# Latent attention: weighted values with one column a query, and rotary parts of two heads turned at once

## The diff under test

The exponentials are divided by their row sums before they are turned, so that the values, not the probabilities, are the stationary operand and the result comes out with one column a query, which is the layout that the projection reads. It is split into high and low parts head by head. The sixteen turns behind the last head are gone, and two units of `pb0` are multiplied inside the ten steps. The rotated query parts of two neighbouring heads lie side by side in 128 columns and are turned together; the shared key part is written twice side by side and turned into two tiles, each with zeros in one half of the rows, so that the rotary product runs over 128 rows. The loads of `wo0` are issued ahead of a wait of SyncE.

```diff
-MLA_FILL = [1] * 6 + [0, 1, 1, 0]
+MLA_FILL = [1] * (HEADS + 2)
...
# SyncE
+            load("wo0")
             sp.wait_ge(ada_done, 2 * DK)
...
-            load("wo0")
             load("wo1")
...
# ScalarE
-            for g in range(4):
-                b = bank_of(f"mr{g}")
-                turned_copy(f"mr{g}", [(qr_t[2 * g + a], b[0:ROPE, a * S:(a + 1) * S], scale) for a in range(2)])
-            turned_copy("kr", [(kr_t, bank_of("kr")[0:ROPE, 0:S], 1.0)])
+            for g in range(2):
+                turned_copy(f"mr{g}", [(va[0][:, g * W:(g + 1) * W], bank_of(f"mr{g}"), scale)])
+            turned_copy("kr", [(kr_t[a][a * ROPE:(a + 1) * ROPE, :], bank_of("kr")[a * ROPE:(a + 1) * ROPE, 0:S], 1.0)
+                               for a in range(2)])
...
-            for g in range(4):
-                turned_hi(f"ob.{g}", a_hi, 2 * g, 2)
+                if i >= 2:
+                    turned_hi(f"mo{i - 2}", ob_hi, i - 2, 1)
...
# VectorE
+            def rows_normalised(n):
+                dve.wait_ge(expd, n + 1)
+                k = 4 * (n % 2)
+                step(dve.reciprocal(st("rinv", k, 4)[:, 0:4:2], st("rsum", k, 4)[:, 0:4:2]))
+                for t, c in ((0, slice(0, P)), (1, slice(P, SC_W))):
+                    p = probs[:, n % 2, 0, c]
+                    i = dve.tensor_scalar(p, p, st("rinv", k + 2 * t, 1), None, ALU.mult)
+                i.then_inc(mixed, 1)
...
-                    rotate1(v.rearrange("p h (a n) -> p h a n", a=2), t, HEADS)
+                    rotate1(v.rearrange("p h (a n) -> p h a n", a=2), t, HEADS,
+                            q_roped[t].rearrange("p (h a n) -> p h a n", h=HEADS, a=2))
+                    k = lat[:, t, QR + KVR:C_W]
+                    step(dve.tensor_copy(k_roped[t].rearrange("p (a n) -> p a n", a=2),
+                                         bass.AP(k.tensor, k.offset, [k.ap[0], [0, 2], [1, ROPE]])))
...
+            for a in range(2):
+                dve.memset(kr_t[a][(1 - a) * ROPE:(2 - a) * ROPE, :], 0.0).then_inc(halves_clear, 1)
...
-                    row_sums(HEADS + i - 1)
+                    rows_normalised(HEADS + i - 1)
                 fill(MLA_FILL[i])
                 if i >= 2:
-                    head_scaled(f"mo{i - 2}", HEADS + i - 2, lambda t: head_out[:, t, i - 2, :], P)
-            for g in range(4):
-                turned_lo(f"ob.{g}", a_hi, a_lo, 2 * g, 2)
+                    turned_lo(f"mo{i - 2}", ob_hi, ob_lo, i - 2, 1)
...
# TensorE
+                if name == "pb0":
+                    pairs_freed(f"mo{2 * part + 1}")
...
+            def weigh_columns(name, p, v):
+                b = turn_bank(name)
+                pe.matmul(b[:, 0:S], v[0], p[:, 0:S], start=True, stop=False)
+                pe.matmul(b[:, P:S], v[1], p[:, S:S + P], start=False, stop=True).then_inc(turned, 1)
...
-            for g in range(4):
-                turn_all(f"mr{g}", [qh[t][:, 2 * g + a, NOPE:MLA_QK] for a in range(2) for t in range(NT)])
-            turn_all("kr", [lat[:, t, QR + KVR:C_W] for t in range(NT)])
+            for g in range(2):
+                b = turn_bank(f"mr{g}")
+                for n in range(4):
+                    i = pe.transpose(b[:, n * P:(n + 1) * P], col(q_roped[n % 2], 2 * g + n // 2), ident)
+                i.then_inc(turned, 1)
+            b = turn_bank("kr")
+            for t in range(NT):
+                i = pe.transpose(b[:, t * P:(t + 1) * P], k_roped[t], ident)
+            i.then_inc(turned, 1)
+            pe.wait_ge(halves_clear, 2)
...
-                        m = pe.matmul(b[:, c], qr_t[i][:, qt], kr_t[:, keys], start=False, stop=True)
+                        m = pe.matmul(b[:, c], qr_t[i // 2][:, qt], kr_t[i % 2][:, keys], start=False, stop=True)
...
-                    pe.wait_ge(expd, HEADS + i)
+                    pe.wait_ge(mixed, HEADS + i)
                     turn_probs(f"mp{i - 1}", probs[:, (i - 1) % 2, 0, :])
...
-                    weigh(f"mo{h}", probs_t[:, h % 2, :], [kvb[t][:, 2 * P * h + P:2 * P * (h + 1)] for t in range(NT)],
-                          P)
-            pe.wait_ge(freed["dve"], TURNS["mo7"][2])
-            turn_rows("ob", lambda t, k: head_out[:, t, k, :])
+                    weigh_columns(f"mo{h}", probs_t[:, h % 2, :],
+                                  [kvb[t][:, 2 * P * h + P:2 * P * (h + 1)] for t in range(NT)])
             fill(0, "pb0")
```

More of the change, by code:

```diff
@@ L181, in plan_turns @@
     order += [(f"oa.{g}", "dve") for g in range(4)]
-    order += [(f"mr{g}", "act") for g in range(4)]
+    order += [(f"mr{g}", "act") for g in range(2)]
     order += [("kr", "act")]
@@ L191, in plan_turns @@
             order.append((f"mo{h - 2}", "dve"))
-    order += [(f"ob.{g}", "dve") for g in range(4)]
     order += [(f"mg.{g}", "dve") for g in range(4)]
@@ L397, in two_blocks @@
         head_out = qk_t[:, :, 0:S].rearrange("p h (t d) -> p t h d", t=NT)
+        ob_hi, ob_lo = (arena_r[:, at1:at2].rearrange("p (h n) -> p h n", h=HEADS)[:, :, a * S:(a + 1) * S]
+                        for a in range(2))
         kvb = [qkv[:, t, 0:2 * D] for t in range(NT)]
         va = [qkv[:, t, 2 * D:3 * D] for t in range(NT)]
-        kr_t = mix[0:ROPE, 0:S]
-        qr_t = [va[h // 4][0:ROPE, (h % 4) * S:(h % 4 + 1) * S] for h in range(HEADS)]
+        kr_t = [va[1][:, a * S:(a + 1) * S] for a in range(2)]
+        q_roped = [lat[:, t, 0:W] for t in range(NT)]
+        k_roped = [lat[:, t, W:W + 2 * ROPE] for t in range(NT)]
+        qr_t = [va[0][:, g * S:(g + 1) * S] for g in range(HEADS // 2)]
         gate1 = mod[:, 2 * D:6 * D].rearrange("p (t n) -> p t n", t=NT)
@@ L551, in two_blocks @@
         roped = sem("rotations_ready")
+        halves_clear = sem("other_halves_of_shared_keys_cleared")
         scored = sem("attention_scores_ready")
@@ L798, in _, with rotate @@
             sp.wait_ge(stored, 16 * NT)
-        def rotate(engine, step, temp, v, cos, sin, nsin, groups):
+        def rotate(engine, step, temp, v, cos, sin, nsin, groups, out=None):
             def over(table, *dims):
@@ L809, in rotate @@
             step(engine.tensor_tensor(by_sin[:, :, 1, :], v[:, :, 0, :], over(sin, groups), ALU.mult))
-            step(engine.tensor_tensor(v, by_cos, by_sin, ALU.add))
+            step(engine.tensor_tensor(v if out is None else out, by_cos, by_sin, ALU.add))
         @block.gpsimd
@@ L1660, in wait_norm, with rotate1 @@
                 dve.wait_ge(rstd_ready, jobs[name][0] + 1)
-            def rotate1(v, t, groups):
-                rotate(dve, step, tmp, v, trig[:, 0, t, :], trig[:, 1, t, :], trig[:, 2, t, :], groups)
+            def rotate1(v, t, groups, out=None):
+                rotate(dve, step, tmp, v, trig[:, 0, t, :], trig[:, 1, t, :], trig[:, 2, t, :], groups, out)
             def row_maxima(n, comps):
@@ L2382, in left @@
                 kind = name.rstrip("0123456789")
+                if kind == "pb":
+                    return ob_hi, ob_lo, 0
                 if kind in ("uq", "ukv", "do"):
@@ L2385, in left @@
                 return a_hi, a_lo, 0
-            pair_of = {"pa0": "oa", "pb0": "ob", "ro0": "re", "do0": "de"}
+            pair_of = {"pa0": "oa", "ro0": "re", "do0": "de"}
             def product_unit(name, part, shift=0, first=None, tokens=(0, 1)):
```

## What the kernel has to compute

```python
cq = rms_norm(cq, q_a_norm[l])
qb = split_heads(cq @ w_uq[l], MLA_HEADS)                  # 8 heads, 128 + 64 columns
qb_nope = qb[..., :MLA_NOPE_DIM]
qb_rope = rope(qb[..., MLA_NOPE_DIM:], positions)
ckv = rms_norm(ckv, kv_a_norm[l])
kv = split_heads(ckv @ w_ukv[l], MLA_HEADS)                # 8 heads, 128 + 128 columns
kb_nope = kv[..., :MLA_NOPE_DIM]
vb = kv[..., MLA_NOPE_DIM:]
kb_rope = rope(k_rope[:, None, :, :], positions)           # one key part, shared by all heads
...
ob = chunk_causal_attention(qb_full, kb_full, vb, MLA_QK_DIM ** -0.5)
y_b = merge_heads(ob) @ w_proj_b[l]
```

## Where the time went without the edit

| what | value |
|---|---|
| median of three runs | 1019.03 us (1018.87 to 1022.45) |
| the profiled execution: its own time, its span | 1020.9 us, 1019.2 us |
| TensorE products busy | 942.7 us, 92% of the span |
| TensorE weight loads busy | 750.4 us, 74% |
| VectorE busy | 682.1 us, 67% |
| ScalarE busy | 523.9 us, 51% |
| GpSimd busy | 247.2 us, 24% |
| traffic | 199.47 MB, 196 GB/s on average |

### One profiled run, no edit

The page is one execution under the profiler, slowest core; times in us unless marked ns, Lnnn a source line. Parts: engine busy times, 40 slices in busy tenths (PEclk is TensorE's granted clock), DMA queues, the critical chain, the costliest instruction groups (busy, mean ns, idle before and its releaser), DMA issues. The chain is left out here.

```text
span 1019.2 us, 12711 instructions
## 1 busy us (share of the span) xinstructions
PE 942.7 (92%) x4374; PEld 750.4 (74%) x4374; DVE 682.1 (67%) x925; ACT 523.9 (51%) x815; POOL 247.2 (24%) x228
## 2 busy tenths in 40 slices
PE   4998999889999999999989998997989889999995
PEld 3887776667777788888768886685777668877784
DVE  3868477835666578787765443797557775686983
ACT  3656566654444534344455446545334465675661
POOL 3586036599411011110019000023100100000001
PEclk9999999999999999999999999999899999999998
DMA  8646836555454888998627655353235084897961
GB/s 272 186 137 200 273 127 197 164 165 165 137 170 150 289 284 298 324 305 297 201 66 223 190 191 166 101 155 103 77 130 171 18 286 165 279 340 248 311 225 42
DMA packets 116149, 199.47 MB, mean 196 GB/s; under 512 B 6361, under 2 KB 63761, under 8 KB 115841
## 3 DMA queue, kind: packets, MB, share of 16 engines
q1 hardware_dynamic: 110192, 177.00, 53.4%
q0 software_dynamic: 5904, 21.78, 6.5%
HBM read 197.70 MB, written 2.62 MB: 197 GB/s over the span
## 5 line engine op out<-in xcount | busy, mean ns | idle before, releaser
L1518 DVE TENSOR_TENSOR w_lo<-raw,w_hi 128x1024 fp32r<-128x1024 f32 x220 | 286.4, 1314 | 145.5 <-ACT w_hi L982 142.7
L2370 PE MATMUL lin<-w_hi,a_hi 128*128 128x512 f32 (+2 forms) x760 | 305.5, 402 | 18.0 <-DVE w_lo L1518 6.2
L2372 PE MATMUL lin<-w_hi,a_lo 128*128 128x512 f32 (+2 forms) x760 | 297.3, 391 | 0.0
L982 ACT ACTIVATE w_hi<-raw 128x1024 fp32r<-128x1024 f32 x220 | 229.5, 1058 | 122.6 <-PE lin L2372 116.6
L2371 PE MATMUL lin<-w_lo,a_hi 128*128 128x512 f32 (+2 forms) x736 | 287.3, 390 | 0.0
L2370 PEld LDWEIGHTS lin<-w_hi,a_hi 128*128 128x128 f32 x760 | 146.0, 192 | 56.1 <-issue 16.9
L2372 PEld LDWEIGHTS lin<-w_hi,a_lo 128*128 128x128 f32 x760 | 145.7, 192 | 30.7
L2371 PEld LDWEIGHTS lin<-w_lo,a_hi 128*128 128x128 f32 x736 | 141.3, 192 | 26.2
L854 POOL TENSOR_SCALAR stat<-stat 128x2 f32<-128x2 f32 (+1 forms) x31 | 10.3, 334 | 506.2 <-ACT idk_t L1095 447.2
L2475 PE MATMUL turn<-cst,arena 128*128 128x128 f32 (+1 forms) x264 | 40.7, 293 | 24.4 <-DMA cst<-in_constants_dram 7.9
L2475 PEld LDWEIGHTS turn<-cst,arena 128*128 128x128 f32 (+1 forms) x264 | 30.4, 145 | 36.7 <-DMA cst<-in_constants_dram 7.9
(11 more groups left out here) (419 smaller groups left out, 1572.2 us busy)
## 6 DMA issues: line engine op xcount, KB each, us to landing
raw<-in_w_in_dram SPq DMA_DIRECT2D x76, 512.0 KB, 4.4
arena<-in_w_ada_dram POOLq DMA_DIRECT2D x32, 512.0 KB, 5.7
raw<-in_w_ffn_gate_dram SPq DMA_DIRECT2D x22, 512.0 KB, 5.1
raw<-in_w_ffn_up_dram SPq DMA_DIRECT2D x22, 512.0 KB, 5.9
raw<-in_w_ffn_down_dram SPq DMA_DIRECT2D x22, 512.0 KB, 4.3
rows<-in_w_ada_dram SPq DMA_DIRECT2D x16, 512.0 KB, 3.9
raw<-in_w_o_dram SPq DMA_DIRECT2D x16, 512.0 KB, 4.6
raw<-in_w_gate_dram SPq DMA_DIRECT2D x16, 512.0 KB, 4.0
```

The source lines that it names most:

```text
L982: act.activation(w_hi[:, s, :], raw[:, s, :], ACT.Copy).then_inc(hi_ready, 1)
L1518: dve.tensor_tensor(w_lo[:, s, :], raw[:, s, :], w_hi[:, s, :].bitcast(F32), ALU.subtract)\
L2370: pe.matmul(dst, l_hi, r_hi, start=start, stop=False)
L2372: return pe.matmul(dst, l_lo, r_hi, start=False, stop=stop)
```

## Measured

New time over old: 0.9928, so faster.

| what | before | changed |
|---|---|---|
| first comparison, median | 1019.41 us (4 runs) | 1013.36 us (1013.20 to 1013.72, 4 runs) |
| ratio to before, 95% interval | | 0.9928, 0.9913 to 0.9943 |
| second comparison, median | 1020.46 us (17 runs) | 1013.05 us (1011.28 to 1015.68, 6 runs) |
| ratio to before, 95% interval | | 0.9923, 0.9907 to 0.9939 |
| the profiled execution: its own time, its span | 1020.9 us, 1019.2 us | 1013.72 us, 1012.1 us |

A forecast was written before the change was run, and what follows sets the result against it. The prediction took TensorE to bound the kernel between 205 and 268 us, with slack on VectorE and ScalarE. Savings of 2.0, 5.2 and 4.5 us summed to 11.7 us, giving 1007.5 us, between 1003.0 and 1013.0 us.

The forecast's parts named there:

- fewer rotary turns: Rotary turns ahead of the scores: ten turns into three banks take about 2.2 us instead of 4.15 us, 2.0 us saved.
- scores over 128 rows: Latent attention's scores: a head's four products take 1.3 us instead of 1.98 us, 5.2 us saved over eight heads.
- the sixteen turns that fall away behind the last head: Tail before the output projection: turns with two waits disappear, two projection units fill the last steps, 4.5 us saved.
- each step's weight unit covers the scaling on VectorE: Weighting steps: normalising adds about 1 us of VectorE work per head, covered by a weight unit of 2.7 us.
- The other side: Later stages: weight queue or GpSimd's 5.3 us per piece sets the pace, TensorE waits; about 1020 us; within 0.5%: 0.11.

## Looking back

### Why the prediction got the direction and the places right, and the size wrong

The prediction said 1007.5 us (1003 to 1013 us) from three terms on TensorE, 11.7 us in all: 2.0 us from fewer rotary turns, 5.2 us from scores over 128 rows, 4.5 us from the sixteen turns that fall away behind the last head. Measured: 1013.36 us beside 1019.41 us, by the ratio of 0.9928 (0.9913 to 0.9943) a gain of 7.3 us; in a second comparison 7.9 us. The median lies 0.4 us above the upper bound; on the 1019.03 us that were known of the kernel before, the ratio gives 1011.7 us, inside it. The gain is about two thirds of the one forecast.

**The main cause of the gain is that the rotary score products run over 128 rows instead of 64.** A head's four score products took 1.98 us and take 1.13 us, 6.9 us over eight heads. With only this undone, the rotary product reading its 64 rows again, a head's scores took 1.98 us again and the kernel 1021.06 us beside 1021.15 us of the kernel before: nothing was left of the gain, within about 1.9 us. It is not the whole cause: with the rotary part alone, and the old weighting with its sixteen turns put back, the kernel gained 3.7 us (1.9 to 5.4 us). Before, the weights of the 64-row product were loaded only as it started, at 214.79 us, after 0.33 us of idle issue time; over 128 rows they are loaded 0.22 us ahead, under the running product. The Trainium skill, TensorEngine Tiling (Array Packing), section Tiling Modes, says that a change of tiling mode, not just of the tile, drains TensorE; the trace agrees, with 0.62 us from start to start where equal modes take 0.43 us.

**The sizes, term by term, in the first trace of each kernel.** Scores: 6.9 us, not 5.2 us; the prediction priced four products at 1.3 us, and they start to start took 1.13 us. Rotary turns: 4.15 us became 2.70 us, but the queries' turns behind them took 0.3 us more, so 1.1 us, not 2.0 us. The steps other than scores and projection units, with the tail: 5.0 us, near the 4.5 us. With 0.3 us lost ahead of the rotary turns that is 12.7 us. That it comes so near the 11.7 us is partly luck: one term was too small, another too large, and they nearly cancel.

**The first step that failed: that the projection's units would cost the same wherever they run.** The sum had no term for them. Sixteen units took 45.1 us before and 47.1 us after, start to start, 2.0 us more. About 0.6 us is pushed onto them by the faster scores: the first product behind each head's scores takes 0.42 us instead of 0.34 us to the next start. About 0.6 us lies in the units of the last two heads, where the next turn came late (the second step). Most of the rest is in the six units behind the last head, whose products start 0.234 us apart instead of 0.227 us, at full granted clock in both; why stays open. So the gain of the stretch, from the first turn ahead of the rotary part to the first turn behind the projection, was 10.7 us (87.31 to 76.63 us). In the second trace of the changed kernel the same stretch took 77.97 us, a gain of 9.3 us.

**The second: that each step's weight unit covers the scaling on VectorE.** For the last two heads it doesn't always. Scaling two probability tiles takes 0.55 us at best, but they lie in SBUF, and GpSimd works there at the same time on the second block's modulation. The lines of GpSimd, VectorE and TensorE at the last head, in the second trace of the changed kernel:

```profile
254.60 2.37 POOL L907 TENSOR_TENSOR mod<-mod,rows 128x1024 f32<-128x1024 f32 x1
255.50 1.81 DVE L1701 TENSOR_SCALAR probs<-probs,stat 128x128 f32<-128x128 f32 x2
257.14 3.94 POOL L906 TENSOR_SCALAR rows<-rows,c_col 128x1024 f32<-128x1024 f32 x1 [0.17 <-POOL mod L907]
257.37 0.55 PE L2496 MATMUL turn<-cst,probs 128*128 128x128 f32 x3 [1.47 <-DVE probs L1701]
```

and at the head before it, in the first:

```profile
250.66 2.41 POOL L907 TENSOR_TENSOR mod<-mod,rows 128x1024 f32<-128x1024 f32 x1
251.46 1.95 DVE L1701 TENSOR_SCALAR probs<-probs,stat 128x128 f32<-128x128 f32 x2
253.24 3.94 POOL L906 TENSOR_SCALAR rows<-rows,c_col 128x1024 f32<-128x1024 f32 x1 [0.17 <-POOL mod L907]
253.47 0.55 PE L2496 MATMUL turn<-cst,probs 128*128 128x128 f32 x3 [0.26 <-DVE probs L1701]
```

GpSimd's operation ends at 256.97 us and the scaling at 257.31 us; in the first trace at 253.07 and 253.41 us. In six of eight heads of the first trace the second scaling ends 0.34 to 0.35 us behind such an operation of GpSimd (TENSOR_TENSOR). TensorE waited 1.47 us in the one trace and 0.26 us in the other; with a scaling of 0.55 us, begun at 255.50 us, the wait of 1.47 us would by my estimate have been about 0.2 us. The Trainium skill, SBUF — State Buffer, section Who interferes with whom, states that VectorE and GpSimd share one pair of ports under an exclusive lock; the trace agrees beside GpSimd's TENSOR_TENSOR, with 1.81 and 1.95 us for a pair that takes 0.55 us at best. Not every overlap costs: in the first head of the first trace the pair took its 0.55 us in the middle of a TENSOR_SCALAR of GpSimd (217.99 to 221.82 us). No run took GpSimd's work out of this stretch.

**The third: that what TensorE gains here arrives at the end in full.** In the first changed trace TensorE was 10.8 us ahead of the kernel before at the first turn behind the projection, 9.7 us at the start of the expert stage and 7.2 us at its end; in the second trace 11.2 us became 9.2 us and 9.6 us, with 1.8 us of it there before the changed part begins. Part of the loss in the middle is seen in the granted clock. In the second trace it fell to half behind a wait of TensorE for VectorE (2.16 us), at a place where it stayed full in the first behind the same wait (2.12 us). Windows of the first trace, then of the second (PE, PEld, DVE, ACT, POOL busy, granted clock, DMA share, GB/s):

```profile
312.00:314.00 2.00, 0.04 (x1) 0.00 (x0) 1.97 (x2) 0.00 (x0) 0.00 (x0) 1.00 0.90 287
314.00:316.00 2.00, 1.84 (x12) 1.69 (x13) 0.62 (x2) 1.15 (x3) 0.00 (x0) 1.00 0.14 48
316.00:318.00 2.00, 2.00 (x10) 1.66 (x9) 0.77 (x2) 1.97 (x4) 0.00 (x0) 1.00 0.00 0
```

```profile
312.00:314.00 2.00, 0.17 (x1) 0.17 (x2) 1.74 (x2) 0.00 (x0) 0.00 (x0) 0.99 0.76 254
314.00:316.00 2.00, 2.00 (x10) 1.90 (x10) 0.47 (x1) 0.85 (x2) 0.00 (x0) 0.50 0.01 3
316.00:318.00 2.00, 2.00 (x8) 1.57 (x7) 0.91 (x2) 1.97 (x4) 0.00 (x0) 0.65 0.00 0
```

Around this place the second trace lost 1.6 us of its lead (11.15 us at the turn behind the projection, 9.54 us at 330 us). The kernel before has a stretch at half clock some 5 us earlier in this work (0.90, 0.50 and 0.74 in the windows of 2 us from 318 to 324 us); against it the first trace, at full clock there, gained nothing (10.83 us ahead at 314 us, 10.85 us at 330 us). So here a stretch at half clock cost 1.6 us at one place and nothing at another. The first trace lost 0.5 and 0.7 us at two other places, where its clock was 0.77 on average over 15 us (0.89 and 1.00 in the kernel before). The expert stage took 2.5 us more in the first trace; the second has 178.56 us there, the kernel before 178.97 us, so this shows in one trace only, and its cause stays open. With these losses the first trace ends 7.0 us and the second 7.8 us ahead, not counting the lead from before the changed part, which is close to what the times show (7.3 and 7.9 us).

A loss of about 1 us in the middle shows without an earlier start too. From the first turn behind the projection to the start of the expert stage the kernel before took 534.8 us, the changed kernel 536.0 and 536.7 us, and the changed kernel with 48 idle products put behind the last head, which reaches that turn about as late as the kernel before, 536.1 and 535.9 us.

**The other side.** The prediction's rival was that weight loads or GpSimd would set the pace later and take the gain back. As a rule of the later stages that is not borne out: with 48 idle products, 10.99 us, put behind the last head of the changed kernel, the time rose by 9.1 us, from 1013.05 to 1022.17 us, where later stages that swallow an earlier start would have left about 6 us. What stays open is whether the change itself makes stretches at half clock more frequent. The mean granted clock was 0.9776 over 43 executions of the kernel before and 0.9758 over ten of the changed kernel, which by my estimate is worth at most 1.8 us (0.0018 of 1013 us), while single executions of the kernel before range from 0.972 to 0.982. With the 48 idle products it was 0.9760 over 22 executions, near the changed kernel's.

### What to carry to other kernels

Look at start-to-start distances, not at row counts or columns: a product over fewer rows between products over all rows can cost more than one over all rows with zeros in half of them. When scaling moves from PSUM to SBUF, check what GpSimd does at that moment; VectorE's slack on average did not help. And add a term for the work that merely moves: here 12.7 us of gains on the busiest engine became 9.3 to 10.7 us at the end of the stretch and 7.3 to 7.9 us in the time.

### What the runs showed of the hardware that was not expected

Two scalings on VectorE, SBUF to SBUF in float32, took 0.55 us at best and up to 1.95 us beside GpSimd's TENSOR_TENSOR, ending 0.34 us behind it. And the granted clock of one and the same kernel fell to half at different places in two executions: at 314 us in one, and at full speed there in the other; the first lost 1.6 us of its lead around that place.
